# Gate products of the first expert table: in the middle of the next unit instead of at the end of their own

**Profiler page.** How to read it: one execution, slowest core, us unless ns; L and a number is a source line. 1 busy time by engine, 2 the same in 40 slices (tenths; PEclk the granted TensorE clock), 3 DMA queues, 4 the chain that set the end, 5 groups by cost and what they waited for, 6 DMA issues and landing times. The chain is left out here.

```text
span 4005.5 us, 49963 instructions
## 1 busy us (share of the span) xinstructions
PE 3587.4 (90%) x19469; PEld 3342.8 (83%) x19469; DVE 2566.9 (64%) x3509; ACT 1084.6 (27%) x984; POOL 1376.4 (34%) x990
## 2 busy tenths in 40 slices
PE   6999997885994988988889989899699999999996
PEld 5888885664884868988889989899599999999995
DVE  4111111885224107999777777777689999898996
ACT  3222221433113213322333333333122222222222
POOL 0000000000000000021688988889245554555551
PEclk8999998766997989999999999999899999999997
DMA  4222222444324345555698899898889999999986
GB/s 164 110 110 110 110 99 92 134 145 161 132 73 179 146 154 180 190 217 208 244 356 339 332 350 339 325 352 328 328 341 360 364 363 361 362 364 361 357 348 227
DMA packets 195963, 983.08 MB, mean 245 GB/s; under 512 B 20593, under 2 KB 68017, under 8 KB 94818
## 3 DMA queue, kind: packets, MB, share of 16 engines
q1 hardware_dynamic: 117074, 523.57, 34.8%
q0 software_dynamic: 60960, 424.18, 27.5%
q10 hardware_dynamic: 17776, 33.27, 2.3%
HBM read 873.43 MB, written 107.52 MB: 245 GB/s over the span
## 5 line engine op out<-in xcount | busy, mean ns | idle before, releaser
L1625 PE MATMUL hidden_hp<-hidden_dense_hi,hidden_whi 128*128 128x384 f32 x2048 | 709.1, 346 | 41.5 <-DVE hidden_wlo L1408 41.5
L2064 PE MATMUL outputs_vp<-outputs_w_hi,outputs_whi 128*128 128x384 f32 x2048 | 686.0, 335 | 36.4 <-DVE outputs_w_lo L1996 35.9
L1626 PE MATMUL hidden_hp<-hidden_dense_lo,hidden_whi 128*128 128x384 f32 x2048 | 696.5, 340 | 0.0
L1627 PE MATMUL hidden_hp<-hidden_dense_hi,hidden_wlo 128*128 128x384 f32 x2048 | 695.8, 340 | 0.0
L2065 PE MATMUL outputs_vp<-outputs_w_lo,outputs_whi 128*128 128x384 f32 x2048 | 685.4, 335 | 0.0
L2066 PE MATMUL outputs_vp<-outputs_w_hi,outputs_wlo 128*128 128x384 f32 x2048 | 685.3, 335 | 0.0
L1554 POOL DMA_INDIRECT hidden_row<-u_rows,expert_ids x192 | 343.7, 1790 | 940.3 <-DVEq L1807 714.9
L1828 DVE CUSTOM_DVE_ANT_0 hidden_row<-hidden_row,hidden_h_row 128x2048 f32<-128x2048 f32 x192 | 438.8, 2297 | 154.9 <-DMA hidden_row<-u_rows,expert_ids 153.9
L1567 POOL TENSOR_SCALAR hidden_spare<-hidden_iota,hidden_seconds 128x128 f32<-128x128 f32 x384 | 478.4, 1258 | 112.1 <-PE hidden_tq L1610 67.1
L1878 POOL DMA_INDIRECT outputs_row<-v_rows,outputs_id x192 | 315.7, 1644 | 552.2 <-DVE accg L2013 507.4
L2013 DVE SCALAR_TENSOR_TENSOR accg<-outputs_row,outputs_w_op,accg 128x2048 f32<-128x2048 f32 x192 | 450.8, 2348 | 51.5 <-DMA outputs_row<-v_rows,outputs_id 48.8
(11 more groups left out here) (313 smaller groups left out, 5055.4 us busy)
## 6 DMA issues: line engine op xcount, KB each, us to landing
hidden_raw<-u_units SPq DMA_DIRECT2D x128, 1024.0 KB, 7.4
outputs_raw<-v_units SPq DMA_DIRECT2D x128, 1024.0 KB, 7.5
w_in_raw<-w_in SPq DMA_DIRECT2D x48, 1024.0 KB, 5.3
hidden<-hidden_hid SPq DMA_DIRECT2D x128, 192.0 KB, 3.9
gate_mat<-hidden_big SPq DMA_DIRECT2D x12, 2048.0 KB, 16.3
outputs_w<-hidden SPq DMA_DIRECT2D x16, 1536.0 KB, 10.0
outputs_g<-gate_mat SPq DMA_DIRECT2D x16, 1536.0 KB, 15.8
w_out_raw<-w_out SPq DMA_DIRECT2D x16, 1024.0 KB, 5.5
```

The costliest lines, as they stand in the source:

```text
L1625: mm(o, un.hi[s][:, x, :], h_hi[:, x, :], start=x == 0, stop=False)
L1626: mm(o, un.hi[s][:, x, :], h_lo[:, x, :], start=False, stop=False)
L1627: ins = mm(o, un.lo[s][:, x, :], h_hi[:, x, :], start=False, stop=x == KT - 1)
L2064: mm(o, un.hi[x][:, at, :], W_hi[s][:, e, :], start=e == 0, stop=False)
```

**Timings so far.**

- time, median of 3: 4016.45 us (4003.96 to 4018.71)
- profiled execution: 4007.31 us, span 4005.5 us
- TensorE busy: 3587.4 us (90%)
- VectorE busy: 2566.9 us (64%)
- GpSimd busy: 1376.4 us (34%)
- ScalarE busy: 1084.6 us (27%)
- gate products, first and last start: 1986.9 and 2815.7 us
- 2000 to 2500 us: TensorE, VectorE, GpSimd busy: 459.13, 374.63, 428.33 us
- the same stretch: granted TensorE clock, DMA share: 0.96, 0.90

**Computes.**

```python
s1 = jnp.einsum('thd,hnd->thn', q[:, :, 0], sub_keys1)      # 128 first keys
s2 = jnp.einsum('thd,hnd->thn', q[:, :, 1], sub_keys2)      # 128 second keys
v1, i1 = lax.top_k(s1, 16); v2, i2 = lax.top_k(s2, 16)
cand_s = v1[..., :, None] + v2[..., None, :]
cand_i = i1[..., :, None] * 128 + i2[..., None, :]
top_s, sel = lax.top_k(cand_s, 16)                          # of 256 pairs, 8 heads
eidx = jnp.take_along_axis(cand_i, sel)
gate = jax.nn.softmax(top_s, axis=-1)
act = gelu(jnp.einsum('thkd,td->thk', u_tab[eidx], xb))
out = jnp.einsum('thk,thkd->td', gate * act, v_tab[eidx])
```

**Change tried.** TensorE issues a unit's gate products in the next unit, after the ninth of its 16 depth slices. ScalarE copies them out one unit later, between the next high part and that unit's Gelu. The store of a finished block is issued one unit later. The one-hots, the gathers and all loads keep their places.

```diff
@@ block.sync
-                for k in gate_groups(n - 2):
+                for k in gate_groups(n - 3):
                     if (k + 1) * B % GT == 0:
                         store_group((k + 1) * B // GT - 1)
@@ block.tensor
                     ins = mm(o, un.lo[s][:, x, :], h_hi[:, x, :], start=False, stop=x == KT - 1)
+                    if x == KT // 2:
+                        for k in gate_groups(n - 1):
+                            gate_matrices(k)
                 ins.then_inc(un.done, 1)
...
-                for k in gate_groups(n):
-                    gate_matrices(k)
@@ block.scalar
                     un.split_hi(act, n + 1, 1 - s)
+                for k in gate_groups(n - 1):
+                    stage_gates(k)
                 act.wait_ge(un.done, n + 1)
...
-                for k in gate_groups(n):
-                    stage_gates(k)
```

**Predicted.** TensorE's pace of 9.22 us a unit, broken by GpSimd-VectorE rounds around twelve two-group units, was taken as the bound. Each round losing 2.8 us more adds 34 us, giving 4050 us, between 3990 and 4085.

**Effect.** Slower: a run takes 1.5% more time than it did.

The changed kernel takes 4072.19 us (median; 4060.85 to 4083.93), the kernel before 4016.34 us in the same comparison: the ratio is 1.0149, with a 95% interval of 1.0129 to 1.0169. The profiled execution after spans 4069.9 us, 64.4 us more than before; the profiled execution before was one of the faster ones, so this is somewhat more than the 56 us between the medians.

A forecast was written before the change was run, and what follows sets the result against it.

The forecast's parts named there:

- GpSimd has no lead to spend: On GpSimd, before the second group's one-hots: it already waits 67.1 us for TensorE's products, so a later release delays it.
- The wait was moved, not removed: On TensorE before a unit: VectorE splits the next weights before building the one-hots, so TensorE must still wait for that split.
- the twelve rounds around a unit with two groups: First table, where units carry two gate groups: each round loses 8.5 us, 2.8 more than before, twelve times 34 us.
- the chain from the second group's one-hots over gathers and dot products to the low part two units on: GpSimd one-hots at 2211.17, gathered row, VectorE's split by 2232.57: 21.4 us, plus 5.5 until release makes a 26.9 us round.
- the stretch with the gate products: First table, 1987 to 2816 us: 84 units need 774 of 829 us, waits of 68.1 us most of the gap.

**Why the prediction was right in direction and short in size.**

The forecast was 4050 us, 34 us slower than before; it came 56 us slower, inside the range of 3990 to 4085.

- **The main cause, as forecast: GpSimd has no lead to spend.** Its one-hots have two sets of buffers, so it may go on only when TensorE has used a set, and it issues the row gathers behind the one-hots. With the products half a unit later, its wait for them grew from 67.1 to 163.4 us, and VectorE's wait for gathered rows from 144.3 to 255.9. With a third set of one-hot buffers, and the products and the store as late as in the change, GpSimd waited 49.0 us, VectorE 156.2, and the kernel took 4019.24 us instead of 4072.19, 1.0013 of the kernel before (0.9999 to 1.0026). What a third set gains in the kernel before was not tried.
- **The products' place alone suffices.** With the products in the middle of the next unit but the store left where it was, the kernel took 4071.62 us. With the products right after the first of the 16 slices of the next unit and the store left where it was, it took 4020.4. These two differ in nothing but the half unit, and it costs 51 us.
- **The wait was moved, not removed, as forecast.** VectorE makes the next unit's low part ahead of the gate one-hots, so a VectorE that is late with rows holds TensorE up all the same. The 68.1 us of waits before the products are gone, and in their place stand 114.5 us before a unit's first matmul. With the products right after the first slice and the store left where it was, a kernel only 7.5 us above the one before, they are 68.9 us: moving the wait won nothing.
- **The step that failed: where the time is lost.** The prediction put all of the loss, 34 us, into the twelve rounds around a unit with two groups: each was to lose 8.5 us instead of 5.7. They did not grow. Counted from unit to unit in the traces, such a unit and the one behind it, the long wait included, take 25.0 us on average, against 26.0 before; the twelve waits make 68.8 us, against 65.7. So the total of 4050 us came near in part by luck.
- **Why those rounds did not grow.** The prediction kept the chain from the second group's one-hots over gathers and dot products to the low part two units on at 21.4 us, as read from one round, and added 5.5 us to it. That round was the shortest of eleven, 24.1 us where their mean is 27.1, so its agreement with the waits measured before was chance. On average over the twelve rounds the chain takes 22.5 us before and 19.0 after, mainly since GpSimd's four one-hots in it take 3.5 us instead of 6.7. In the round shown they take 2.59 us, while VectorE makes its own one-hots up to 2236.61 us and then stands idle. The Trainium skill, "GPSIMD Engine Reference", section "Specifications", says that GpSimd shares its SBUF interfaces with VectorE and contends with VectorE instructions of two SBUF inputs; the trace agrees, with 2.36 us beside an idle VectorE (kernel before, 2220.39 us) and 8.60 us for four such one-hots while VectorE made dot products and a low part, each from two tiles in SBUF.
- **What came in its place: waits in the units between.** The five units between two such rounds take 53.9 us together instead of 47.5, which is twelve times 6.4 us. Eighteen further waits, 45.7 us in sum, lie there but for two. The prediction took the units with one group to run at TensorE's pace; they do not, once GpSimd's release is half a unit later. Twelve of the eighteen, 27.5 us, end with a late gathered row, six, 18.2 us, with a table load behind the later store. With the store left where it was, all waits of over 0.3 us end with late rows, and they make 116.5 us.
- **A term left out: the clock.** After a wait of 4.66 us the matmuls start 0.32 us apart for some 5 us, at a granted clock of 0.50, then 0.17 at 1.00. Mainly through more such waits the table's matmuls take 29.6 us more, from start to start; the gate products, which followed the waits before, give 11.4 us of it back. The Trainium skill, "TensorE: Matmul & The Clock Gate", section "Part 1: The HAM clock gate", states two levels of the clock, 1.2 and 2.4 GHz; the trace agrees, with 0.32 us at the lower and 0.17 at the higher for the same matmul.
- **A cost not priced: the store.** Put one unit later alone, in the kernel before, it takes 4046.5 us, 33 us more. It overlaps with the other: undoing it in the changed kernel gives nothing back (4071.62), undoing it where the products come early gives 21.5 us (4041.91 to 4020.4). With the third set of buffers the later store stays, and the kernel is only 6 us above the kernel before. It is not harmless there: 28.5 us of TensorE's waits end with a late table load, none before. Late rows make only 39.9 us there, against 67.9 before, and that pays for it. The third set with the store left where it was has not been tried.
- **A misread span.** The prediction gave the stretch with the gate products as 1987 to 2816 us, 829 us long; the first products start at 1940.6, and five of the 96 groups lie ahead of 1987. So its waits of 68.1 us did not even fit into the 829 - 774 = 55 us that it called idle. With the right start the gap is about 100 us, and the waits are 68 of them. The forecast did not rest on it.

**What to carry to other kernels.**

Moving a consumer later to give its producers slack also returns their buffers later: ask who waits for those buffers, what that engine issues behind them, and whether it has a lead. Here a third set of 128x128 one-hots paid for the half unit. A chain read from a single round is a sample of one: take the mean of all rounds before adding to it. And look at the order of work on the late engine: if it does the next critical piece ahead of the one that was waited for, the wait only changes its name.

**What the runs showed that was not expected.**

- Issuing behind a 2 MB store is not free on SyncE. In the kernel with only the store later, the next two DMA instructions took 5.48 and 6.15 us to issue, against a median of 0.33. In the kernel before, where the next load came 13.9 us after the store, it took 0.43. The reason was not tried.
- The products in the middle of the next unit cost 58 us alone, the later store 33 us alone, and both together 56 us. An experiment that undoes the later store (4071.62 against 4072.19) would have called it harmless; only the kernel before with that part alone showed its cost.
- ScalarE's wait for table loads is no guide to the time: 10.0 us in the kernel before, 56.9 us in a kernel that is 1.0143 of it, and 153.4 us in one that is 1.0013 of it. What counts is the part that reaches TensorE: 28.5 us of the 153.4, and none of the 56.9.
- A long wait of GpSimd for the products has two sources. It is 163.4 us with the change, but also 148.6 us with the store alone one unit later and the products in their old place.
